# Hybrid decoder layer on eight cores: interleaved first value tiles, moved turns and splits, and the residual input loaded through the weight ring

**Profiler page.** How to read it: one execution, slowest core, us unless ns; L and a number is a source line. 1 busy time by engine, 2 the same in 40 slices (tenths; PEclk the granted TensorE clock), 3 DMA queues, 4 the chain that set the end, 5 groups by cost and what they waited for, 6 DMA issues and landing times.

```text
span 293.9 us, 3565 instructions; the slowest of 8 cores (287.6 to 293.9 us)
## 1 busy us (share of the span) xinstructions
PE 264.2 (90%) x1344; PEld 223.4 (76%) x1344; DVE 172.4 (59%) x254; ACT 135.7 (46%) x252; POOL 29.3 (10%) x38
## 2 busy tenths in 40 slices
PE   8899699999599999995999998999999999997090
PEld 7578488888488979885888886888888898876070
DVE  0364770457627467967987632333832689895236
ACT  2564742437424467656764332332623485752320
POOL 1340000000000023103005000000000340050000
PEclk9999989999999999999999999999999999997668
DMA  5999933400400052254244031002030232505302
GB/s 130 293 293 256 305 126 74 143 0 2 142 3 0 2 143 71 74 143 138 76 146 143 0 99 46 0 2 71 1 143 2 71 115 65 167 13 140 148 0 71
DMA packets 8944, 28.34 MB, mean 96 GB/s; under 512 B 992, under 2 KB 1888, under 8 KB 8928
## 3 DMA queue, kind: packets, MB, share of 16 engines
q1 hardware_dynamic: 8928, 28.12, 32.6%
HBM read 27.59 MB, written 0.52 MB: 96 GB/s over the span
## 4 chain that ended last, share of the span: by engine, by line
PE 65%; DMA 15%; DVE 10%; ACT 4%; issue 3%; SPq 2%; DVEq 0%; ACTq 0%
PE ps L482 30%; PE ps L428 18%; PE ps L503 6%; DMA v_raw<-in_w_v 4%; DMA w_raw<-in_w_v 4%; DMA x_raw<-in_xT 3%; DMA res_raw<-in_x_own 3%; PE ps L577 3%; PE ps L540 3%; DVE keep L854 3%; PE ps L556 2%; PE ps L592 2%; DVE w_lo L807 2%; ACT w_hi L633 1%; PE ps L601 1%
## 5 line engine op out<-in xcount | busy, mean ns | idle before, releaser
L482 PE MATMUL ps<-w_hi,x_hi 128*128 128x512 f32 x128 | 51.0, 398 | 2.9 <-DVE k_lo L815 2.9
L482 PE MATMUL ps<-w_lo,x_hi 128*128 128x512 f32 x128 | 50.6, 395 | 0.0
L482 PE MATMUL ps<-w_hi,x_lo 128*128 128x512 f32 x128 | 50.4, 394 | 0.0
L428 PE MATMUL ps<-x_hi,w_hi 128*128 128x512 f32 x112 | 43.9, 402 | 1.2 <-ACT x_hi L633 1.2
L428 PE MATMUL ps<-x_hi,w_lo 128*128 128x512 f32 x112 | 42.6, 391 | 0.0
L428 PE MATMUL ps<-x_lo,w_hi 128*128 128x512 f32 x112 | 42.5, 391 | 0.0
L807 DVE TENSOR_TENSOR w_lo<-w_raw,w_hi 128x1024 fp32r<-128x1024 f32 x25 | 30.4, 1238 | 19.9 <-ACT w_hi L633 19.7
L633 ACT ACTIVATE w_hi<-w_raw 128x1024 fp32r<-128x1024 f32 (+2 forms) x35 | 34.8, 1010 | 13.4 <-DMA w_raw<-in_w_v 8.4
L854 DVE TENSOR_TENSOR_SCAN keep<-keep,first 128x512 f32<-128x512 f32 (+1 forms) x24 | 30.4, 1266 | 4.7 <-ACT take L715 4.6
L633 ACT ACTIVATE vv<-ps 128x512 fp32r<-128x512 f32 x16 | 9.6, 600 | 49.3 <-PE ps L482 49.3
L869 DVE TENSOR_TENSOR vv<-ps,vv 128x512 fp32r<-128x512 f32 x16 | 11.1, 691 | 33.6 <-ACT vv L633 33.5
(11 more groups left out here) (100 smaller groups left out, 431.7 us busy)
## 6 DMA issues: line engine op xcount, KB each, us to landing
w_raw<-in_w_qg SPq DMA_DIRECT2D x14, 512.0 KB, 4.2
w_raw<-in_w_out SPq DMA_DIRECT2D x8, 512.0 KB, 3.9
x_raw<-in_xT SPq DMA_DIRECT2D x7, 512.0 KB, 8.4
w_raw<-in_w_k SPq DMA_DIRECT2D x6, 512.0 KB, 5.6
w_raw<-in_w_v SPq DMA_DIRECT2D x5, 512.0 KB, 5.9
v_raw<-in_w_v SPq DMA_DIRECT2D x3, 512.0 KB, 12.6
qg_raw<-in_w_qg SPq DMA_DIRECT2D x2, 512.0 KB, 15.5
x_raw<-in_xT SPq DMA_DIRECT2D x2, 256.0 KB, 6.1
```

The source lines that it names most:

```text
L428: mm = nc.tensor.matmul(ps[:, bank, :], w, x, start=(k == 0 and product == 0), stop=last)
L482: mm = nc.tensor.matmul(ps[:, PROJ[kt % 2], :], x, w, start=(k == 0 and product == 0), stop=(k == KT - 1 and product == 2))
```

**Timings so far.**

- time, median of 2 runs: 295.02 us (294.34 to 295.7)
- profiled execution: its own time / its span: 295.9 us / 293.9 us (slowest core, core 2)
- spans of the 8 cores: 287.6 to 293.9 us
- mean granted TensorE clock of the cores: 0.955 to 0.978
- PE (TensorE matmul) busy: 264.2 us, 90%
- DVE (VectorE) / ACT (ScalarE) / POOL (GpSimd) busy: 172.4 / 135.7 / 29.3 us
- chain that ended last, by engine: PE 65%, DMA 15%, DVE 10%, ACT 4%, issue 3%

**Reference program.**

```python
proj = jnp.einsum('bsd,de->bse', x, w_in)
q, k, v, g = jnp.split(proj, 4, axis=-1)
...
z = jnp.einsum('bhqd,bhkd->bhqk', qb, kb).astype(jnp.float32) * scale
past = jnp.arange(q1)[None, :] < jnp.arange(q0, q1)[:, None]
log_1mb = jnp.where(past, jax.nn.log_sigmoid(-z), 0.0)
rev_cs = lax.cumsum(log_1mb, axis=log_1mb.ndim - 1, reverse=True)
log_w = jax.nn.log_sigmoid(z) + rev_cs - log_1mb
w = jnp.where(past, jnp.exp(log_w), 0.0)
outs.append(jnp.einsum('bhqk,bhkd->bhqd', w.astype(v.dtype), vb))
...
y = jnp.einsum('bse,ed->bsd', o * jax.nn.silu(g), w_out)
return layer_norm(DEEPNORM_ALPHA * x + y, ln_g, ln_b)
```

**Modification.**

1. The first two value tiles of group 0 are computed together, contraction chunk by chunk, in the score banks 2 and 3 instead of one after the other in banks 0 and 1. The first chunk waits for no key's split; the tiles' readers take them from those banks.
2. Turns of pairs 0 and 4 stand ahead of a value tile (and of later splits) where they stood behind it.
3. The split of the third quarter of the second value weights moves from pair 3, ahead of its first scores, to pair 4. Splits of the output weights stand elsewhere among pairs 4 to 7.
4. `x_own`, the residual's input, has no buffer of its own any more and isn't loaded behind the norm's parameters: it takes a place in the ring ahead of the last two output weights, and is split before the last keys are read. The residual's matmuls stand behind the values of pair 7 and one more output step.
5. The first scores of pair 7 stand ahead of the last quarter of that pair's keys. The output steps among and behind them are reordered.

```diff
 ...
-QG_, K_, V_, WO_ = range(4)
+QG_, K_, V_, WO_, RES_ = range(5)
 FIRST = 2
 ...
 K_AFTER_TILES = {2: (0, 6), 5: (1, 2), 6: (1, 6)}
-TILES_AFTER_K = {(0, 0): 0, (1, 0): 4, (1, 4): 5}
+TILES_AFTER_K = {(0, 2): 0, (1, 0): 4, (1, 4): 5}
+FIRST_TILES = 2
 RAWS = 2
 ...
-    steps += [*tile(0, 0), *tile(0, 1), ("qg", 0, 0), ("qg", 0, 1), *split(1, QG_), ("v", 0, 2), ("turn_qg", 0, 0),
+    steps += [("v_both", 0, 0), ("v_read", 0, 0), ("v_read", 0, 1), ("qg", 0, 0), ("qg", 0, 1), *split(1, QG_), ("v", 0, 2), ("turn_qg", 0, 0),
               ("v_read", 0, 2), *tile(0, 3), ("z", 0, 0), ("z", 0, 1), *tile(0, 4), ("z", 0, 2), ("k_read", 1, 0),
-              ("k_read", 1, 1), ("qg", 1, 0), ("qg", 1, 1), *split(2, QG_), *tile(0, 5), ("turn_qg", 1, 0),
-              *turn(0, 0, 1, 2), *tile(0, 6), ("z", 1, 0), ("z", 1, 1), *tile(0, 7), ("z", 1, 2)]
+              ("k_read", 1, 1), ("qg", 1, 0), ("qg", 1, 1), *turn(0, 0, 1), ("v", 0, 5), *split(2, QG_),
+              ("v_read", 0, 5), ("turn_qg", 1, 0), *turn(0, 2), *tile(0, 6), ("z", 1, 0), ("z", 1, 1), *tile(0, 7), ("z", 1, 2)]
 ...
         steps += [("qg", p, 0), ("z", o, 1), ("qg", p, 1), ("z", o, 2), *split(p + 1, QG_), ("k", p, (0, 0)),
-                  ("k", p, (0, 1)), ("k_read", p, 0), *turn(o, 0), ("turn_qg", p, 0), ("k", p, (1, 0)), *turn(o, 1, 2),
+                  *[("split_w", 1, (V_, 2))] * (p == 4), ("k", p, (0, 1)), ("k_read", p, 0), *turn(o, 0), ("turn_qg", p, 0), ("k", p, (1, 0)), *turn(o, 1, 2),
                   ("split_w", 1, (V_, 1 if p == 3 else 3)), ("k", p, (1, 1)), ("k_read", p, 1), *values(o),
-                  ("gate", o, 0), *split(p + 1, K_)] + [("split_w", 1, (V_, 2))] * (p == 3) + [("z", p, 0)]
+                  ("gate", o, 0), *split(p + 1, K_), ("z", p, 0)]
     steps += [("v", 1, 0), ("z", 4, 1), ("z", 4, 2), ("v_read", 1, 0), *tile(1, 1), ("qg", 5, 0), ("qg", 5, 1),
-              *split(6, QG_), *tile(1, 2), *tile(1, 3), *turn(4, 0, 1, 2), ("turn_qg", 5, 0), ("k", 5, (0, 0)),
+              *split(6, QG_), *tile(1, 2), *turn(4, 0, 1), *tile(1, 3), *turn(4, 2), ("turn_qg", 5, 0), ("k", 5, (0, 0)),
               ("k", 5, (0, 1)), ("k_read", 5, 0), ("k", 5, (1, 0)), ("k", 5, (1, 1)), ("k_read", 5, 1), *split(6, K_),
 ...
-    steps += [("k", 6, (0, 0)), *values(4), ("gate", 4, 0), ("split_wo", 0, 0), ("k", 6, (0, 1)), ("k_read", 6, 0),
-              *turn(5, 0), ("k", 6, (1, 0)), *turn(5, 1, 2), ("split_wo", 1, 0), ("k", 6, (1, 1)), ("k_read", 6, 1),
-              *values(5), ("gate", 5, 0), *split(7, K_), ("z", 6, 0)]
-
-    steps += [("qg", 7, 0), ("z", 6, 1), ("qg", 7, 1), ("z", 6, 2), ("split_wo", 2, 0), ("k", 7, (0, 0)),
-              ("k", 7, (0, 1)), ("k_read", 7, 0), *turn(6, 0), ("turn_qg", 7, 0), ("split_wo", 3, 0), ("k", 7, (1, 0)),
-              *turn(6, 1, 2), ("split_wo", 4, 0), ("k", 7, (1, 1)), ("k_read", 7, 1), ("z", 7, 0), *values(6),
-              ("gate", 6, 0), ("z", 7, 1), ("z", 7, 2), ("split_wo", 5, 0)]
-
-    steps += [("out", 0, 0), ("out", 0, 1), ("out", 1, 0), ("out", 1, 1), ("out", 2, 0), ("out", 2, 1), *turn(7, 0, 1),
-              ("out", 3, 0), ("out", 3, 1), *turn(7, 2), ("split_wo", 6, 0), ("res", 0, 0), ("out", 4, 0), ("out", 4, 1),
-              *values(7), ("gate", 7, 0), ("split_wo", 7, 0), ("residual", 0, 0), ("out", 5, 0), ("out", 5, 1),
+    steps += [("k", 6, (0, 0)), ("split_wo", 0, 0), *values(4), ("gate", 4, 0), ("k", 6, (0, 1)), ("k_read", 6, 0),
+              *turn(5, 0), ("split_wo", 1, 0), ("k", 6, (1, 0)), *turn(5, 1, 2), ("split_wo", 2, 0), ("k", 6, (1, 1)),
+              ("k_read", 6, 1), *values(5), ("gate", 5, 0), *split(7, K_), ("z", 6, 0)]
+
+    steps += [("qg", 7, 0), ("z", 6, 1), ("qg", 7, 1), ("z", 6, 2), ("split_wo", 3, 0), ("k", 7, (0, 0)),
+              ("split_wo", 4, 0), ("k", 7, (0, 1)), ("k_read", 7, 0), *turn(6, 0), ("turn_qg", 7, 0), ("k", 7, (1, 0)),
+              *turn(6, 1, 2), ("z", 7, 0), ("k", 7, (1, 1)), ("split_wo", 5, 0), ("res", 0, 0), ("k_read", 7, 1)]
+
+    steps += [("values", 6, 0), ("values", 6, 1), ("out", 0, 0), ("out", 1, 0), ("z", 7, 1), ("z", 7, 2), ("o_read", 6, 0),
+              ("o_read", 6, 1), ("gate", 6, 0), ("out", 0, 1), ("out", 1, 1), ("out", 2, 0), ("out", 2, 1), *turn(7, 0, 1),
+              ("out", 3, 0), ("out", 3, 1), *turn(7, 2), ("split_wo", 6, 0), ("out", 4, 0), ("out", 4, 1),
+              ("split_wo", 7, 0), *values(7), ("gate", 7, 0), ("out", 5, 0), ("out", 5, 1), ("residual", 0, 0),
               ("out", 6, 0), ("out", 6, 1), ("out", 7, 0), ("out", 7, 1)]
 ...
-RING = [(K_, 0, 0), (V_, 0, 0)] + [(WO_, n, 0) if step == "split_wo" else (i[0], n, i[1]) for step, n, i in STEPS
-                                   if step == "split_wo" or step == "split_w" and n]
+RING = [(K_, 0, 0), (V_, 0, 0)] + [
+    {"split_wo": (WO_, n, 0), "res": (RES_, 0, 0), "split_w": (i and i[0], n, i and i[1])}[step] for step, n, i in STEPS
+    if step in ("split_wo", "res") or step == "split_w" and n]
 RING_AT = {item: at for at, item in enumerate(RING)}
 ...
         ln_par = over("ln_par", "x_hi", DM, [P, 2, DM])
-        res_raw = over("res_raw", "x_hi", 3 * DM, [P, DM])
         y = over("y", "x_lo", DM, [P, DM])
-        res = res_raw[:, :]
-
         res_hi, res_lo = (t[:, :, :].rearrange("p k q -> p (k q)") for t in (own_hi, own_lo))
 ...
                 engine.wait_ge(wo_split, WO_ORDER.index(n) + 1)
+            elif part == RES_:
+                engine.wait_ge(res_split, 1)
             elif part == K_ and n < FIRST:
 ...
                 engine.wait_ge(raw_loaded[at % RAWS], 16 * (at // RAWS + at % RAWS))
+
+        def v_bank(g, kt):
+            return (PROJ if g or kt >= FIRST_TILES else ZB)[kt % 2]
 ...
                 wait_split(sp, *RING[at - RAWS])
-                if part == WO_:
-                    sp.dma_start(raw_of(part, n, u), w_out[n]).then_inc(raw_sem(part, n, u), 16)
+                if part in (WO_, RES_):
+                    sp.dma_start(raw_of(part, n, u), w_out[n] if part == WO_ else x_own).then_inc(raw_sem(part, n, u), 16)
                 else:
 ...
             sp.dma_start(ln_par[:, 1, :], ln_b.broadcast_to([P, DM])).then_inc(ln_loaded, 16)
-            sp.dma_start(res, x_own).then_inc(ln_loaded, 16)
             for n, cols in enumerate(STORES):
 ...
                 mm.then_inc(v_done, 1)
+
+            def project_first_v():
+
+                for k in range(KT):
+                    if k % 2 == 0:
+
+                        wait_split(pe, V_, 0, k // 2)
+                    start = W_COLS[V_].start + k * V_COLS
+                    for kt in range(FIRST_TILES):
+                        for product in range(3):
+                            x = (x_hi, x_hi, x_lo)[product][:, k, kt * P:(kt + 1) * P]
+                            w = (w_hi, w_lo, w_hi)[product][:, start:start + V_COLS]
+                            last = k == KT - 1 and product == 2
+                            mm = nc.tensor.matmul(ps[:, ZB[kt], :], x, w, start=(k == 0 and product == 0), stop=last)
+                            if last:
+                                mm.then_inc(v_done, 1)
 ...
                     pe.wait_ge(sigmoids_done, n - len(ZB) + 1)
+                else:
+
+                    pe.wait_ge(v_split, n + 1)
                 products = 3 if c == 0 else 2
 ...
                     project_v(p, i)
+                elif step == "v_both":
+                    project_first_v()
                 elif step == "turn_qg":
 ...
                         act.wait_ge(k_done, 2 * FIRST)
-                src = ps[:, PROJ[j % 2], :].rearrange("p (n d) -> p n d", d=HEAD)
+                src = ps[:, v_bank(g, j), :].rearrange("p (n d) -> p n d", d=HEAD)
                 copy(value_tiles(j)[0], src).then_inc(v_hi_done, 1)
 ...
-                    act.wait_ge(ln_loaded, 48)
+                    wait_raw(act, RES_, 0, 0)
                     act.wait_ge(consts_loaded, 32)
 ...
                     copy(ident_r[:, :], ident[:, :])
-                    nc.scalar.activation(res_hi, res, ACT.Copy, scale=ALPHA).then_inc(res_hi_done, 1)
+                    nc.scalar.activation(res_hi, raw_of(RES_, 0, 0), ACT.Copy, scale=ALPHA).then_inc(res_hi_done, 1)
                 elif step == "qg" and i == 1:
 ...
                 hi, lo = value_tiles(j)
-                src = ps[:, PROJ[j % 2], :].rearrange("p (n d) -> p n d", d=HEAD)
+                src = ps[:, v_bank(g, j), :].rearrange("p (n d) -> p n d", d=HEAD)
                 nc.vector.tensor_tensor(lo, src, hi.bitcast(F32), ALU.subtract).then_inc(v_split, 1)
 ...
                     dve.wait_ge(res_hi_done, 1)
-                    nc.vector.scalar_tensor_tensor(res_lo, res, ALPHA, res_hi.bitcast(F32), ALU.mult,
+                    nc.vector.scalar_tensor_tensor(res_lo, raw_of(RES_, 0, 0), ALPHA, res_hi.bitcast(F32), ALU.mult,
                                                    ALU.subtract).then_inc(res_split, 1)
 ...
-            dve.wait_ge(ln_loaded, 48)
```

(1 more changed line is left out.)

**Estimate beforehand.** TensorE, busy for 90% of the span, was taken to bound the kernel, with gains where it stands idle. The terms 4 + 3 + 2 + 1 + 7 = 17 us gave 279.0 us, range 272.0 to 287.0.

**Outcome.** Change in run time: -3.8%.

The changed kernel took 284.70 us (median of 11 runs, 283.09 to 309.54) against 296.32 us for the kernel before (10 runs on the same chips, 294.34 to 310.49). The ratio is 0.9616, with a 95% interval of 0.9574 to 0.9659: faster by 3.8%, some 11.4 us. The time lies inside the range that was forecast, 5.7 us above the 279.0 us named in it. The highest times of both kernels come from runs in which the chip granted a lower clock; the ratios leave such runs out.

The account below looks back on a forecast made before the run.

Parts of the forecast that it names:

- the end: Residual and last output matmuls: the x_own wait goes and the clock rises, less 3 us taken back; about 7 us gained.
- the turns: Pair 0's turn waited 3.00 us for splits of two earlier turns: 3 us gained; pair 4's turns about 1 us more.
- the first tiles: First value tiles in the score banks: no wait for keys (2.89 us), less low clock; about 4 us gained.
- the moved split: Value-weight split from pair 3 to pair 4: pair 3's scores lose a 3.10 us wait, part may return; 2 us counted.
- a wait of 7.4 us: Residual waited 7.38 us for x_own's late load; through the ring it lands before the last keys are done, removing the wait.
- 2.8 us of clock: Last output matmuls ran 7.4 us at clock 0.62; at full clock they would take 4.6 us, 2.8 us less.
- a debit of 3 us: Around the last pair: VectorE crowded by two more splits, and the last gate must be waited for; 3 us taken back.
- the 1.6 us of clock in the forecast: Granted clock from 31.0 to 47.3 us averaged 0.90; some 1.6 us lost to the level of 1.2 GHz.
- its strongest way to no gain: Ring's two slots make ScalarE wait in the pairs, crowded VectorE delays last scores: 290 us; chance of within 2% 0.06.

**Why the prediction was right, and where a step of it missed.**

**The outcome and its main cause.** The prediction said 279.0 us (272.0 to 287.0), faster by over 2% with a chance of 0.92. Measured were 284.70 us and a ratio of 0.9616 (0.9574 to 0.9659). The main cause of the gain is that x_own is no longer loaded last. Before, it was issued at 266.5 us and TensorE stood still for 7.38 us for it on the slowest core. With x_own through the weight ring and nothing else but its split's place changed, the kernel before became 7.4 us faster (ratio 0.9751, 0.9688 to 0.9813). With the steps of the last two pairs and of the output moved as well, it became 8.5 us faster (0.9713, 0.9664 to 0.9762).

The total fell inside the range partly because misses offset each other: by the terms as measured below, the end and the turns gave 2.2 us more than forecast, the first tiles and the moved split 7.8 us less.

**The end, forecast at 7 us: right in mechanism, a little low.** The parts were a wait of 7.4 us, 2.8 us of clock and a debit of 3 us for a crowded VectorE and the last gate. The kernel with only the end changed measured 8.5 us. From first to last output matmul the median core took 28.2 us before and 18.6 us after, 9.6 us less. The clock in that stretch went from 0.77 to 1.00, as forecast. So the debit was the part that was sized too high. The last gate cost nothing: the output matmuls of two pairs and the residual's filled the time, and TensorE was busy for 7.13 of the final 7.14 us. VectorE's crowding showed in waits of only 0.54 and 0.95 us.

**The first value tiles, forecast at about 4 us: right in mechanism, too large.** The wait of up to 2.89 us went away, and so did the lower clock behind it. But both were read from core 2: the eight cores waited 1.25 to 2.89 us, and the clock from 31.0 to 47.3 us was 0.90 on three of them and 1.00 on five (1.00 on all after), so the 1.6 us of clock in the forecast wasn't there on most cores. With the tiles put apart again, in a kernel that had the split of the value weights back in its old place, the time rose from 280.86 to 283.04 us, 2.2 us, and the ratio from 0.9509 to 0.9555, 1.4 us. The two intervals overlap, and the two were timed on different chips, with a clock of 1.00 and mostly 0.81 ahead of the tiles; two kernels profiled on one chip, with and without the interleaving, differ by 0.8 us when the q matmuls begin.

**The turns ahead of value tiles, forecast at 3 + 1 us: borne out together, not one by one.** The prediction put the wait of 3.00 us down to the splits of two earlier turns. In the trace the turn starts at 80.78 us, behind the split of the first one alone (it ends at 80.64 us, the second's at 81.24 us), whose bank it takes; a value tile ahead of it helps either way. The wait of 3.00 us became two of 1.02 and 0.81 us, and one of 1.23 us in pair 4 disappeared, 2.4 us together. Between the kernel with the end's changes alone (0.9713) and the one that has the turns moved too, with the tiles apart and the split in its old place (0.9555), lie 4.7 us. Each ratio is uncertain by some 0.4 to 0.5%, and the two kernels were timed on different chips. On the median core the stretch from the first q matmul to the last matmul is 2.9 us shorter with the turns moved (228.0 and 225.1 us). What makes up the rest of the 4.7 us wasn't isolated.

**The split of the third quarter of the second value weights, moved from pair 3 to pair 4 and counted as 2 us of gain: this step failed.** The prediction took the 3.10 us ahead of pair 3's scores as won (1.33 to 3.10 us on the eight cores) and let "part" come back. In fact more came back than went: 5.30 to 7.09 us of standing still, and behind it a stretch at a lower clock. With the split put back the changed kernel took 280.86 us (0.9509 against 0.9616), so the move cost 3.2 us by the ratios, and some 6 us on the median core of the profiled executions (its last matmul at 273.5 and 267.5 us); the move alone made the kernel before 6.4 us slower (1.0215, 1.0158 to 1.0271). The term is off by 5 us or more, which is most of the 5.7 us between forecast and time. By the other terms as measured, the sum is 8.5 + 4.7 + 1.4 - 3.2 = 11.4 us. (The four are steps from one kernel to the next, so their sum must come out at the whole; each single one has the uncertainty of its ratios.)

What the step overlooked is what stands behind the moved split in ScalarE's and VectorE's lists. In pair 3 the sigmoids of its scores stood behind it; in its new place it is the read of pair 4's keys and of pair 3's first turn, and TensorE needs that turn's bank for the third turn. The load can't come sooner, for its slot is freed by a split that VectorE does behind three scans (141.55 us in the changed kernel; the load lands at 145.96 us). The test for this kept TensorE's instructions and the sequence of loads and moved the split five reads later: 279.66 us (0.9449, 0.9402 to 0.9495), with that wait at 0.73 us or less. That is 1.8 us less than with the split in pair 3 (0.9509; the intervals overlap, and the chips were different), near the 2 us that the prediction had counted: it is the place among the reads that turned the move into a loss. It isn't that the ring is too slow for pair 4, which the prediction named as its strongest way to no gain: the same loads in the same sequence pass with TensorE waiting 0.73 us at most once the two engines don't stand ahead of needed work.

**The clock's share of such a wait.** In the changed kernel, core 1, the granted clock was 0.57 in the 5.24 us behind the wait, so an estimated 2.3 us (0.43 of 5.24 us) were lost on top of the 5.37 us. Busy time by stretch of that kernel, the wait, then what follows:

```profile
144.40:149.76 5.36, 0.00 (x0) 0.03 (x1) 2.66 (x5) 3.73 (x11) 0.00 (x0) 0.78 0.42 133
149.76:155.00 5.24, 5.24 (x16) 4.33 (x17) 3.45 (x8) 1.79 (x3) 0.00 (x0) 0.57 0.28 94
155.00:160.00 5.00, 5.00 (x32) 4.40 (x31) 3.25 (x5) 3.98 (x7) 1.08 (x2) 1.00 0.27 97
```

The two levels show plainly in another kernel, the one with x_own through the ring alone: 512-column matmuls started 0.23 us apart ahead of a wait of 3.37 us and 0.43 us apart behind it, the levels of 2.4 and 1.2 GHz. The Trainium skill, in "TensorE: Matmul & The Clock Gate", section "Part 1: The HAM clock gate", describes the gate as having these two levels, with the lower one granted after idleness and lifted by sustained work. These rows agree; not every wait of 3 us brings the lower level, as the last section shows.

**What to carry to other kernels.**

When one list orders every engine's work, moving a step that waits for a load doesn't take the wait away: ask, on each engine that walks through it, what stands behind it at the new place, and who needs that first. A load that a ring's slot holds back belongs behind the reads that TensorE needs next; here five reads' distance turned 5.4 us of standing still into 0.7 us. And a small tensor that nobody needs until the end can go ahead of the last big ones, which was worth 7.4 us here: an idle TensorE loses the wait, and often the clock behind it as well.

**What the runs showed of the hardware that was not expected.**

Waits of nearly the same length left different clocks behind. In the kernel before, core 2, TensorE idled 3.10 us ahead of pair 3's scores, and the next 5.2 us had a clock of 1.00; with the split back in pair 3, the same place, core 2, 3.18 us of idle were followed by 4.75 us at 0.65. The stretch behind the shorter one:

```profile
139.30:144.50 5.20, 5.20 (x23) 4.29 (x24) 5.07 (x8) 4.08 (x7) 0.00 (x0) 1.00 0.40 120
```

So a wait of some 3 us came with or without 1.7 us of lost clock (0.35 of 4.75 us), and one core of eight that pays it can set the time: in that kernel core 2's last matmul came at 271.5 us, the median core's at 267.5 us.

The granted clock can also be lower with no idle time ahead of it. In the two kernels timed on the second chip (the changed kernel with the split five reads later, and the one with the tiles apart), core 2's clock was 0.81 in every stretch from 20 to 40 us, with TensorE busy throughout and 512-column matmuls some 0.26 us apart; on the first chip, in the changed kernel with the split back in pair 3, it was 1.00 from 26 to 31 us on all eight cores, with 0.23 us. Not all cores of a die had it at once: of cores 4 to 7, which are one die, 4 and 5 had 0.81 and 6 and 7 had 1.00 from 26 to 31 us in the one kernel, and the other way round in the other. What sets it off wasn't tested.
